# First pair ahead of the last projections, merge gates in the last head: a change to a hybrid encoder layer

**Trace summary.** The page is one execution under the profiler, slowest core; times in us unless marked ns, Lnnn a source line. Parts: engine busy times, 40 slices in busy tenths (PEclk is TensorE's granted clock), DMA queues, the critical chain, the costliest instruction groups (busy, mean ns, idle before and its releaser), DMA issues.

```text
span 2075.8 us, 38176 instructions; the slowest of 8 cores (2059.9 to 2075.8 us)
## 1 busy us (share of the span) xinstructions
PE 1896.4 (91%) x11478; PEld 1013.9 (49%) x11688; DVE 885.1 (43%) x1645; ACT 1212.3 (58%) x2097; POOL 655.8 (32%) x1142
## 2 busy tenths in 40 slices
PE   4899999999997899999899889998999988999998
PEld 2555545555553344454555545554555543444443
DVE  3435444444443311366444635453544425322226
ACT  5687777777776633213177767775777868211124
POOL 1415433343331233320252634433243222222210
PEclk9999999999999999999999999999999999999999
DMA  8761342342344366559764555538265563334227
GB/s 204 87 74 33 44 60 34 52 58 36 52 61 52 55 115 107 87 118 248 176 74 52 62 63 72 57 54 82 47 79 67 73 79 35 33 32 41 21 83 262
DMA packets 327612, 162.12 MB, mean 78 GB/s; under 512 B 240572, under 2 KB 312252, under 8 KB 327416
## 3 DMA queue, kind: packets, MB, share of 16 engines
q0 software_dynamic: 238208, 63.45, 34.5%
q1 hardware_dynamic: 89208, 96.22, 15.3%
HBM read 171.77 MB, written 51.30 MB: 107 GB/s over the span
## 4 chain that ended last, share of the span: by engine, by line
PE 80%; issue 6%; ACT 4%; DVE 4%; DMA 3%; POOL 2%; DVEq 0%; POOLq 0%; SPq 0%; ACTq 0%; another core or an unknown queue 0%
PE psP L952 14%; PE psZ L1114 11%; PE psP L963 9%; PE psP L1114 8%; PE psP L992 6%; PE psZ L1033 5%; PE psO L1097 5%; PE psZ L1068 5%; PE psZ L1046 5%; PE psZ L1126 3%; PE psO L1114 3%; PE psP L1126 2%; DMA W<-w_in 1%; DVE acc L1344 1%; PE psP L1001 1%
## 5 line engine op out<-in xcount | busy, mean ns | idle before, releaser
L952 PE MATMUL psP<-hT,W 128*128 128x512 bf16 (+1 forms) x1753 | 392.7, 357 | 21.7 <-DVE kvst L1280 6.9
L1344 DVE TENSOR_TENSOR acc<-acc,SP 128x512 bf16<-128x512 bf16 (+3 forms) x584 | 255.0, 437 | 352.2 <-ACT SP L1193 314.5
L1185 ACT ACTIVATE E<-psZ 128x1024 f32<-128x1024 f32 (+3 forms) x344 | 305.4, 888 | 123.9 <-PE psZ L1033 62.1
L1201 ACT ACTIVATE AT<-psZ 128x512 bf16<-128x512 f32 (+2 forms) x344 | 188.7, 548 | 134.0 <-PE psZ L1068 125.8
L963 PE MATMUL psP<-W,hT 128*128 128x256 bf16 x2048 | 259.2, 274 | 4.8 <-DVE qT L1267 4.0
L952 PEld LDWEIGHTS psP<-hT,W 128*128 128x128 bf16 x1792 | 159.6, 99 | 187.6 <-issue 32.8
L1068 PE MATMUL psZ<-acc,negones 128*128 128x512 bf16 (+3 forms) x576 | 199.0, 346 | 52.3 <-DVE acc L1344 49.3
L963 PEld LDWEIGHTS psP<-W,hT 128*128 128x128 bf16 x2048 | 198.5, 98 | 61.7 <-issue 9.7
L1046 PE MATMUL psZ<-SP,negtri 128*128 128x512 bf16 (+2 forms) x580 | 210.5, 368 | 8.5 <-ACT SP L1193 6.8
L1193 ACT ACTIVATE SP<-E 128x512 bf16<-128x512 f32 (+2 forms) x344 | 201.1, 585 | 0.2
L1442 POOL CAST ktokb<-kvst 128x256 bf16<-128x256 f32 x128 | 62.0, 484 | 416.1 <-DVE kvst L1280 415.7
(11 more groups left out here) (164 smaller groups left out, 2660.8 us busy)
## 6 DMA issues: line engine op xcount, KB each, us to landing
W<-w_in POOLq DMA_DIRECT2D x128, 256.0 KB, 8.9
k_p<-kvst SPq DMA_DIRECT2D x128, 128.0 KB, 2.1
v_p<-kvst SPq DMA_DIRECT2D x128, 128.0 KB, 2.2
xt<-xp SPq DMA_DIRECT2D x32, 512.0 KB, 5.1
o<-xp SPq DMA_DIRECT2D x32, 512.0 KB, 6.1
y_p<-o SPq DMA_DIRECT2D x32, 512.0 KB, 5.2
xs<-xp SPq DMA_DIRECT2D x16, 512.0 KB, 11.2
cst<-ck POOLq DMA_DIRECT2D x32, 256.0 KB, 7.5
```

Source lines behind the costliest of these rows:

```text
L952: ins = e.matmul(ps[u.b][:, 0:p.wd], lhsT=W[p.u.slot][:, kc, col, :], rhs=hT[:, kc, p.t0:p.t0 + p.wd], start=kc == 0, stop=kc == KC - 1)
L1185: e.activation(out=E[i % 2][0:K, a:b], in_=psZ[z.b // 2][0:K, a:b], func=AF.Exp).then_inc(s_e, 1)
L1201: e.activation(out=ATb[0:K, a:c], in_=psZ[z.b // 2][0:K, a:c], func=AF.Exp).then_inc(free[z.b], 1)
L1344: e.tensor_tensor(out=un["out"][0:K, a0:a0 + n], in0=un["in"][0:K, a0:a0 + n], in1=sp[0:K, off:off + n], op=ALU.add).then_inc(s_acc, 1)
```

**Timings so far.**

- time, median of 3 runs: 2074.43 us (2074.09 to 2075.8)
- the profiled execution: 2077.33 us; span of its slowest core (core 6) 2075.8 us
- spans of the eight cores: 2059.9 (core 2) to 2075.8 us
- mean granted TensorE clock: 0.983 to 0.987 of full speed
- TensorE busy: 1896.4 us (91%)
- ScalarE, VectorE, GpSimd busy: 1212.3 (58%), 885.1 (43%), 655.8 us (32%)
- the chain that ended last: TensorE 80%, issue 6%, ScalarE 4%, VectorE 4%, DMA 3%, GpSimd 2%

**Reference program.**

```python
h = rmsnorm(x, norm_g)
q, k, v, ga, u, gb, mg = split_proj(h, w_in)          # 8 heads x 128, u and gb 1024, mg 2048 wide
# stick-breaking attention: z = q.k / sqrt(128), strictly causal
log_beta = log_sigmoid(z)
log_1m   = where(mask, log_beta - z, 0)
after    = cumsum(log_1m, reverse=True) - log_1m       # sum over later keys
att      = where(mask, exp(log_beta + after), 0) @ v
# pooling branch: 4 groups, windows 2, 4, 8, 16
pb = (trailing_mean(u) - u) @ w_pool * pool_scale
# merge
y_a = (att * silu(ga)) @ w_br_a
y_b = (pb * silu(gb)) @ w_br_b
x   = x + (sigmoid(mg_a) * y_a + sigmoid(mg_b) * y_b) @ w_out
y   = rmsnorm(x, final_g)                              # k, v and the last 15 rows of u are outputs too
```

**Patch.** Head 0's projections are split: the last three groups (six in the second sequence) run after the first two pairs' logits and the first pair's exp and ln, and `lump(s, 0)` runs after them. The zeroing of a chain's sums is issued a chain earlier. The first gates of the merge (three matmul groups) run in the last head, among the last pooling groups; the two half-groups of pooling of that head form one list; a pooled row's cast (`pbf`) stands behind the first half of the next group. The weight load of slot 1 in the second sequence moves from the fourth to the sixteenth projection group, and three pooling groups go first in that sequence's head 0. The count of banks is rounded up to a multiple of eight ahead of the merge.

```diff
-    def pool_groups(s, half):
+    def pool_groups(s, halves, held):
...
-        for (tc, t0, wd) in cs:
+        for (half, (tc, t0, wd), end_chunk) in [(hf, ch, ch == b_chunks(s, hf)[-1]) for hf in halves for ch in b_chunks(s, hf)]:
+            g = 3 - half // 2
+            u = BU[(s, g)]
...
-                out.append(late + pieces + sums)
+                out.append(pieces[:1] + late + pieces[1:] + sums)
...
-        out.append(late)
+        out.append(held[:1] + late)
         out += zps
-        return out
+        return out + [held[1:]]
+
+    pre_gate = {}
+
+    def merge_gates(s):
+
+        def gate(i, j, skip):
+            def f():
+                if skip:
+                    tick("pj")
+                use = pj_bank()
+                pre_gate[(s, i, j)] = use
+                add("mgate", s=s, u=MU[(s, 0)], j=j, t0=512 * i, use=use)
+            return f
+        return [("pe", 1.74, gate(0, 0, False)), ("pe!", 1.74, gate(0, 1, True)), ("pe!", 1.74, gate(1, 0, False))]
...
+        kinds = [p["kind"] for p in pairs if p["first"]]
+
+        def zero():
+
+            if kinds:
+                add("zero", n=tick("zeroed"), s=s, x=dict(hn=count["norm"], kind=kinds.pop(0)))
...
-                add("zero", n=chain["n"], s=s, x=dict(hn=count["norm"], kind=p["kind"]))
...
+            ahead = 3 if s > 0 and h == 0 else 0
+            out += flat[:ahead]
+            flat = flat[ahead:]
...
-        lump(s, 0)
+        zero()
+        zero()
         a1(0)
         a1(1)
+        pairs[0]["hn"] = count["norm"]
         add("E", x=pairs[0])
         add("SP", x=pairs[0])
+        for it in rest:
+            run_pieces(it)
+        lump(s, 0)
...
-                nh = (first_of[hw + 1] - 2 if hw + 1 < NH else S - 2) - start
+                nh = (first_of[hw + 1] - 2 if hw + 1 < NH else S - 1) - start
...
+            if pairs[i]["last"]:
+                zero()
             if i + 2 < S:
                 a1(i + 2)
...
+        count["all"] += -count["all"] % 8
...
-                     x=dict(bb=[all_bank() for _ in range(4)], gat=ready[("gat", s, tc)], z=ready[("z", s)]))
+                     x=dict(bb=[pre_gate.get((s, i, k)) or all_bank() for k in range(4)],
+                            todo=[k for k in (0, 1, 3, 2) if (s, i, k) not in pre_gate], gat=ready[("gat", s, tc)], z=ready[("z", s)]))
...
-            while gi < len(prj):
+            while gi < len(prj) - 3:
                 run_pieces(prj[gi])
                 gi += 1
+            behind = prj[gi:]
...
-            for k, it in enumerate(prj):
+            behind = prj[-6:]
+            for k, it in enumerate(prj[:-6]):
                 run_pieces(it)
                 if k in (1, 2):
                     add("out_fin", x=late_outs[k - 1])
-                if k == 3:
+                if k == len(prj) - 7:
                     load_next(MU[(s - 1, 7)].slot)
-        plan_attention(s)
+        plan_attention(s, behind)
```

More of the change, by code:

```diff
@@ L422, in build_nc, with pool @@
     zp_of = {}
-    def pool_groups(s, half):
-        g = 3 - half // 2
-        u = BU[(s, g)]
+    def pool_groups(s, halves, held):
         out = []
-        cs = b_chunks(s, half)
         late, zps = [], []
-        for (tc, t0, wd) in cs:
+        for (half, (tc, t0, wd), end_chunk) in [(hf, ch, ch == b_chunks(s, hf)[-1]) for hf in halves for ch in b_chunks(s, hf)]:
+            g = 3 - half // 2
+            u = BU[(s, g)]
             p = dict(g=g, tc=tc, wd=wd, t0=t0, uh=Uhist if tc < NQ else Uhist_s, fix=tc == 0, n=tick("pool"), s=s)
-            end = half % 2 == 1 and tc == cs[-1][0]
+            end = half % 2 == 1 and end_chunk
             for j in range(2):
                 pieces = group("u", s, 0, u, tc, t0, wd, ("u", s, g, tc, j), j=j, p=p)
-                def pool(p=p, j=j, end=end):
+                def pool(p=p, j=j, end=end, g=g, u=u):
                     x = dict(p, u=ready[("u", s, g, p["tc"], j)], lev=count.get("lev", 0), nfix=count.get("fix", 0),
@@ L446, in pool, with pbf @@
                         load_next(u.slot)
-                def pbf(p=p, j=j):
+                def pbf(p=p, j=j, g=g):
                     add("pbf", s=s, g=g, j=j, x=p["x%d" % j])
                 sums = [("bg", 0.0, pool)]
-                out.append(late + pieces + sums)
+                out.append(pieces[:1] + late + pieces[1:] + sums)
                 late = [("bg", 0.65, pbf)]
@@ L456, in pool_groups, with zp @@
                 hold = {}
-                def zp(p=p, d=d, hold=hold):
+                def zp(p=p, d=d, hold=hold, g=g):
                     hold["use"] = pj_bank()
@@ L461, in zp, with zpe @@
                     add("zp", s=s, g=g, j=d, use=hold["use"], x=p)
-                def zpe(p=p, d=d, hold=hold):
+                def zpe(p=p, d=d, hold=hold, g=g):
                     add("zp_ev", s=s, g=g, j=d, use=hold["use"], x=dict(p, gb=gb_use[(s, 2 * g + d, p["tc"])]))
@@ L531, in build_nc, with plan_attention @@
     a1_at = {}
-    def plan_attention(s):
+    def plan_attention(s, rest):
         pairs = []
@@ L586, in head_extras @@
             gr = proj_groups(s, h + 1) if h + 1 < NH else []
[L587 to L590, removed]
+            halves = HALVES[min(s, 1)][h]
+            flat = pool_groups(s, halves, merge_gates(s) if h == NH - 1 else []) if halves else []
             out = []
@@ L994, in tensor @@
                     ins.then_inc(full[u.b], 1)
+                elif p.kind == "mgate":
+                    weights(w, p.u, [])
+                    w.wait_ge(free[u.b], u.k)
+                    for kc in range(KC):
+                        ins = e.matmul(ps[u.b][:, :], lhsT=W[p.u.slot][:, kc, p.j, :], rhs=hT[:, kc, p.t0:p.t0 + 512],
+                                       start=kc == 0, stop=kc == KC - 1)
+                    ins.then_inc(full[u.b], 1)
                 elif p.kind == "zp":
@@ L1103, in tensor @@
                     weights(w, p.u, [])
-                    for j in (0, 1, 3, 2):
+                    for j in x["todo"]:
                         b = bb[j]
@@ L1183, in scalar @@
                     z, i, K, a, b = x["z"], x["i"], x["K"], x["n0"], x["n1"]
+                    w.wait_ge(s_hn, x.get("hn", 0))
                     w.wait_ge(full[z.b], z.f)
```

**Forecast.** TensorE is busy 91% of the span, so only its idle time and the slow clock after long gaps can be won. Terms of 8, 4, 6 and 2 us sum to 20 us at most, to 2054 us; forecast 2057 us, range 2044 to 2070.

**After the run.** Faster: a run takes 0.64% less time than it did.

The changed kernel took 2062.78 us (median of five) against 2074.43 us: a ratio of 0.9936, 95% interval 0.9923 to 0.995, so 11.7 us faster. The profiled execution took 2061.78 us; its slowest core is core 1, with a span of 2060.2 us.

What follows compares the result with a forecast made beforehand.

Steps and rivals of the forecast that it cites:

- The step on running sums: Waits for running sums, 49.3 us, most following softplus: zeroing earlier and later pooled rows touch few of them, 2 us.
- The step on the gates: Last heads: three merge gates run in the four waits for pooled rows, 10.9 us; 6 us for both sequences.
- The step on the weight load: Change of sequence: load issued after the sixteenth group no longer delays a store of v; 8 us, only on the slowest core.
- other side: Change of sequence: late load or held stores bring back the 7 us stall, reordered pool work delays sums; 2080 us, slower 0.05.
- The step on the first softplus: Start of attention, both sequences: projections fill TensorE's waits of 4.35 and 2.49 us for the first softplus; 4 us for both.
- The doubt that was put beside it: Start of attention: silu and its tables still precede the second exponential, so part of the wait moves to the third pair's logits.

**Why the prediction was right, and where its terms were wrong.**

The forecast was 2057 us with a range of 2044 to 2070 us; the kernel took 2062.78 us, 11.7 us less than before where 17.4 us were forecast. Direction and range hold. The terms behind the sum do not, and that the total came so near is in part luck: two gains were much larger than counted, and one gain was lost entirely to a part of the change that the sum left out. By place (mean of the cores), last head, merge and third head of sequence 1 won 20.5 us, where 8 us were counted for gates, casts and zeroing in both sequences; the two starts were to win 12 us and together lost 4.7 us.

The main cause of the gain is the order of VectorE's work in the last head of sequence 1. Before, it stood 12.7 us there at casts of pooled rows that GpSimd had not summed yet, and the running sums of attention waited behind the casts. Last head and merge of that sequence fell from 303.3 to 287.3 us: 7.6 us came when the cast was put behind the first half of the next group and nothing else was changed, 1.4 us more with all of the change but the merge gates and the bank rounding, and the last 7.0 us with these. The three shares hold for this order of adding; other orders were not run.

- The step on running sums: of 49.3 us of waits for them most were taken to follow softplus, so earlier zeroing and later casts got 2 us. This step failed. A wait is listed under what came last, and the list does not show what had held that engine before. In the last head of sequence 1 TensorE waited 11.2 us for running sums; with the cast alone put later 3.9 us were left. With the zeroing alone put earlier the third head went from 82.9 to 78.7 us: there GpSimd had issued a weight load for 3.55 us just ahead of the zeroing. How much the earlier zeroing is worth in time is not settled (ratio 0.9988, 0.9974 to 1.0002).
- The step on the gates: three merge gates run in the idle time of the last heads, 6 us for both sequences. The mechanism is right in sequence 1, where gates and bank rounding are worth 7.0 us. In sequence 2 they cost: without them last head and merge took 310.3 us instead of 315.3 us. TensorE stood 1.90 us for a bank held by a gate whose sigmoid had not run and 3.19 us for one held by the last pooling rows, and began the merge at half clock. So both together give 2.0 us, not 6.
- The step on the weight load: moved out of the store's way, it wins 8 us on the slowest core only. The mechanism was shown: with that load moved alone, the longest store of k or v took 2.7 to 3.2 us, and no core took over 44.9 us from the last output matmul to the first sums, where before one took 52.4 us. That the slowest core alone had the wait was wrong: before, VectorE stood for such a store on all eight cores (5.9 to 11.9 us) and TensorE for VectorE behind it (1.6 to 6.9 us; 1.6 us on the quickest). The Trainium skill says under "Issuing engines are not separate DMA queues" in "DMA: Bandwidth & Descriptors" that DMAs begun by different engines run on the same 16 DMA engines and interleave; the trace agrees as far as it goes, a store from SyncE took 15.82 us behind a load from GpSimd where the median of such stores is 2.2 us. But the gain never reached the end. What the sum left out is that the change also puts three pooling groups first in that head. VectorE then stood 6.38 and 6.31 us at their casts, TensorE 4.46 and 6.12 us, and the clock was granted at half behind it. Start and first head took 149.7 us, 4.8 us more than before; without those groups they took 139.4 us. My "other side" had named reordered pool work that delays sums, but priced it as unlikely.
- The step on the first softplus: projections fill the wait for it, 4 us for both starts. The doubt that was put beside it, that part of the wait moves on, should have been the whole of it. Silu and two table loads of 1.28 us still stand ahead of the second exponential, and TensorE waits 2.84 us for the exponential behind it instead of 4.35 us for softplus, with slow matmuls behind the one wait as behind the other. With the first pair alone moved, sequence 1 gained 2.3 us; in the full change through the second head 0.1 us. The Trainium skill's "ScalarE: Activation LUTs", under "What ACT_TABLE_LOAD costs", gives 1.28 us for the load and, with a drain, 2.66 us for a switch. The load agrees; of the drain nothing is seen here, from the end of silu (84.45 us) to the exponential (85.76 us) it is 1.31 us.

**What to carry to other kernels.**

In an engine that works in order, look at what stands behind an instruction that waits for a slow producer: the price shows on another engine under another name. Totals of waits can stay equal while the waits change their place, so cut both traces at the same pieces of work. When a change moves work ahead, price the wait for that work's own producer: here three groups put first spared TensorE a wait of 3.3 to 5.3 us for weights on four of eight cores, and cost 10.3 us in the mean.

**What the runs showed that I had not expected.**

A long hole cost twice: behind holes of 4.46 us and 6.12 us at the start of sequence 2 TensorE's clock was granted at 0.50 from 1031 to 1040 us, and four matmuls took 1.91 us where four took 1.03 us shortly before. And a stretch can change its time through the clock with no longer wait in it. With the zeroing alone put earlier, the last head of sequence 1, which has many small holes, took 3.1 us longer. Over the eight cores each of four kernels (before, and with the weight load, the first pair or the zeroing alone changed) its length goes with its granted clock: at a mean of 0.929 it took about 2 us longer than at 0.952, at 0.886 about 4 us longer. After the whole change that head is granted 1.00 on every core. By these steps 2 to 4 us of its gain may be clock, which is an estimate, for no run parts the clock from the waits. Why the earlier zeroing brought a lower clock is open.
